# GLU weights of the first tile loaded in row pieces of 8 KB, with TensorE multiplying zeros between the pieces, in an eight-core decoder layer

## What was changed

- The GLU weights of all four column blocks come in eight pieces, one for each kc: 128 rows of 8 KB (1 MB). Four staging places; pieces 4 to 7 are issued when DVE and POOL have narrowed the piece four before. DVE narrows two of the four 512-column parts of each piece, POOL the other two; ACT narrows nothing.
- The loads of x for tiles 1 and 2 stand behind all pieces on SP.
- `head` opens seven banks (gg 0 to 3 and gv 0 to 2 of tile 0) and does, for each kc, one matmul into each; between two kc PE does five matmuls with zeros into an otherwise unused bank (`idle_turns(5)`), and six behind each of the transposes 5, 6, 7 of tile 0.
- The order of stage 1 is tile by tile. The transposes of tile 1 stand behind j 6 and j 7 of tile 0, four each; the row steps of tile 1 stand between the evacuations of tile 0's `gv` 0 to 4; tiles 2 and 3 follow the same pattern as the later ones.
- POOL: slots 7 and 10 arrive within stage 1; slots 11, 12, 13 behind a wait for both first `a_load`s, ahead of the first taps.
- Stage 2: s 5, s 6 and s 7 stand one place earlier among the `gb` jobs; the w_o steps stand four among `zb` and four among `yb`; `moments` stands within the third `v` chunk and L995 ahead of `uf` 5 to 7.

```diff
-WO_PLACES = [("zb", 1), ("zb", 4), ("zb", 7), ("v", 1), ("v", 3), ("u", 2), ("u", 4), ("yb", 3)]
+WO_PLACES = [("zb", 1), ("zb", 3), ("zb", 5), ("zb", 7), ("yb", 0), ("yb", 1), ("yb", 2), ("yb", 3)]
...
-UNITS = [(0, 0), (1, 0), (0, 1), (1, 1)] + [(i, h) for i in range(2, NT) for h in range(2)]
+HEAD = [("gg", 0, j) for j in range(4)] + [("gv", 0, j) for j in range(3)]
...
+    if i == 0:
+        return [(1, 4 * (j - 6) + k) for k in range(4)] if j >= 6 else []
+    k = 2 * (j - 3)
...
+        jobs += [("gb", i, 0), ("s", i, 5), ("s", i, 6), ("gb", i, 1), ("s", i, 7), ("gb", i, 2), ("gb", i, 3)]
...
+            def idle_turns(n):
+
+                for _ in range(n):
+                    pe.matmul(sbank[:, :], ones_bf[:, :], sg[3], start=True, stop=True)
+
+            def head():
+
+                filled = [begin(*key) for key in HEAD]
+                for kc in range(8):
+                    pe.wait_ge(d_w, 2 * kc + 2)
+                    pe.wait_ge(a_hT, kc + 1)
+                    for bank, (kind, _, j) in zip(filled, HEAD):
+                        last = pe.matmul(bank[:, :], slot(0 if kind == "gg" else 1)[:, kc, j * 128:(j + 1) * 128],
+                                         hT[0][:, kc, :], start=(kc == 0), stop=(kc == 7))
+                        if kc == 7:
+                            last.then_inc(pe_job, 1)
+                    if kc < 7:
+                        idle_turns(5)
+                channels(begin("gv", 0, 3), slot(1), 3, hT[0])
...
             for kc in range(5, 8):
                 transpose(0, kc)
-            first_half()
-            for unit in UNITS[1:]:
-                glu(*unit)
+                idle_turns(6)
+            for i in range(NT):
+                glu(i)
...
+            dve.memset(sg[3], 0.0)
...
+            for kc in range(8):
+                dve.wait_ge(l_w32[kc], 16)
+                for k, cb in ((0, 2), (1, 0)):
+                    dve.tensor_copy(out=slot(k)[:, kc, :], in_=w32[kc % 4][:, cb * T:(cb + 1) * T]).then_inc(d_w, 1)
...
-            for q in range(2, NT):
-                if q == 2:
-                    places = [(0, k) for k in (4, 5, 5, 6, 6, 7, 7, 7)]
-                elif q == 3:
-                    places = [(2, k) for k in (0, 0, 1, 1, 1, 2, 2, 2)]
+            for q in range(1, NT):
+                if q == 1:
+                    places = [(0, k) for k in (0, 1, 1, 2, 2, 3, 3, 4)]
...
+            for kc in range(8):
+                pool.wait_ge(l_w32[kc], 16)
+                for k, cb in ((2, 3), (3, 1)):
+                    pool.tensor_copy(out=slot(k)[:, kc, :], in_=w32[kc % 4][:, cb * T:(cb + 1) * T]).then_inc(p_w, 1)
...
-            pool.wait_ge(l_hr[0], 128)
-            arrive(7, 10, 11, 12, 13)
+            for k in range(2):
+                pool.wait_ge(l_ap[k], 16)
+            arrive(11, 12, 13)
             pool.wait_ge(l_cwp, 16)
             pool.wait_ge(pe_job, at[("gv", NT - 1, 7)] + 1)
             for g in range(NSLOT):
                 taps(g)
...
+            for kc in range(8):
+                if kc >= 4:
+                    sp.wait_ge(d_w, 2 * (kc - 4) + 2)
+                    sp.wait_ge(p_w, 2 * (kc - 4) + 2)
+                sp.dma_start(out=w32[kc % 4], in_=win_d[kc * 128:(kc + 1) * 128, 0:4 * T]).then_inc(l_w32[kc], 16)
             x_load(1)
-            sp.wait_ge(a_w, 4)
-            sp.wait_ge(d_w, 4)
-            block32(2)
-            sp.wait_ge(pe_job, at[("ada", 0)] + 1)
-            block32(3)
             x_load(2)
```

More of the change, by code:

```diff
@@ L52, in bank_jobs @@
     jobs = [("tr", 0, kc) for kc in range(5)] + [("ada", 0), ("ada", 1)] + [("tr", 0, kc) for kc in range(5, 8)]
-    jobs += [("gg", 0, j) for j in range(4)] + [("gv", 0, j) for j in range(4)] + [("tr", 1, kc) for kc in range(8)]
-    for i, h in UNITS[1:]:
-        for j in range(4 * h, 4 * h + 4):
+    jobs += HEAD + [("gv", 0, 3)]
+    for i in range(NT):
+        for j in range(4 if i == 0 else 0, 8):
             jobs += [("gg", i, j), ("gv", i, j)]
@@ L299, in build_nc @@
     stat_buf = lambda key: {"x": 6, "v": 0, "o": 2}[key[0]] + key[2] % {"x": 4, "v": 2, "o": 4}[key[0]]
-    sg_groups = [("gg", NT - 1)]
+    sg_groups = [("gg", i) for i in range(NT)]
     for _i in range(NT):
@@ L359, in stepwise, with glu @@
                 last.then_inc(pe_job, 1)
[L361 to L376, removed]
+            def glu(i):
+                if i >= 2:
                     pe.wait_ge(a_hT, 8 * i + 8)
-                if (i, h) == (0, 1):
-                    pe.wait_ge(p_w, 20)
-                for j in range(4 * h, 4 * h + 4):
+                elif i == 0:
+                    head()
+                    pe.wait_ge(p_w, 16)
+                for j in range(4 if i == 0 else 0, 8):
                     if (i, j) == (1, 0):
@@ L568, in sg_free @@
                     act.wait_ge(sg_reader[kind], 8 * i + j - 3)
-                else:
+                elif (kind, i) != ("gg", 0):
                     k0, i0 = sg_groups[sg_groups.index((kind, i)) - 1]
                     act.wait_ge(sg_reader[k0], 8 * i0 + j + 5)
[L573 to L577, removed]
             act.wait_ge(d_init, 1)
             act.activation(out=sg[0][:, 0:1], in_=neghalf[:, 0:1], func=AF.Sigmoid)
-            act.wait_ge(l_w32[0][0], 16)
-            for kc in range(4):
-                act.activation(out=slot(0)[:, kc, :], in_=w32[0][0][:, kc, :], func=AF.Identity).then_inc(a_w, 1)
             act.wait_ge(d_ada, 2)
@@ L988, in mix @@
                     uf(k)
-                    if k in (2, 4):
-                        wo_at(i, ("u", k))
-                for k in range(5, 8):
-                    uf(k)
                 if i == NT - 1:
@@ L995, in mix @@
                     dve.tensor_copy(out=mrow, in_=job("mt")[0:64, 0:128]).then_inc(d_mr, 1)
+                for k in range(5, 8):
+                    uf(k)
                 for j in range(8):
```

140 lines of the change are left out of this document (49 added, 91 removed).

## The program it belongs to

```python
mod = c @ w_ada + b_ada;  shift, scale, gate = split(mod, 3)
h = rmsnorm(x, g_pre) * (1 + scale) + shift
p = h @ w_in        # eight blocks of 1024 columns
a = p[A_VAL] * sigmoid(p[A_GLU])                     # GLU
y = silu(layernorm(causal_depthwise_conv31(a)))
y_a = (y * silu(p[A_SILU])) @ w_conv_out
v = layernorm(gelu(p[B_V]));  s = tril(w_s) v + b    # per head, chunks of 128 positions
y_b = (gelu(p[B_U]) * s * silu(p[B_SILU])) @ w_sgu_out
m = sigmoid(p[G_A]) * y_a + sigmoid(p[G_B]) * y_b
out = rmsnorm(x + gate * (m @ w_o), g_final)
```

## Where the time went without the edit

| | us |
|---|---|
| median of 3 runs | 1454.17 (1452.66 to 1472.92) |
| profiled execution, its own time | 1465.2 |
| span of its slowest core (core 0) | 1463.6 |
| spans of all cores | 1432.3 to 1463.6 |
| PE busy on core 0 | 1350.2 (92% of the span) |
| DVE, ACT, POOL busy | 774.4, 477.6, 205.3 |

### One profiled run, no edit

One profiled execution on the slowest core, in us unless ns is written; L12 is line 12 of the kernel. 1 busy time (PEld: TensorE's weight loads), 2 busy tenths in 40 slices (PEclk: granted clock), 3 DMA queues, 4 the chain that ended last, 5 costly groups with the idle time before them and its releaser, 6 DMA issues.

```text
span 1463.6 us, 20813 instructions; the slowest of 8 cores (1432.3 to 1463.6 us)
## 1 busy us (share of the span) xinstructions
PE 1350.2 (92%) x6729; PEld 650.1 (44%) x6863; DVE 774.4 (53%) x1413; ACT 477.6 (33%) x798; POOL 205.3 (14%) x202
## 2 busy tenths in 40 slices
PE   3599999993899999999999898989999999999997
PEld 1244445541445454545444454544444444444443
DVE  2344544410655646474746556455665665655644
ACT  0222223322324242333323242424434334334332
POOL 0131211111301212121212011110000000000000
PEclk8889999997899999999999999999999999999999
DMA  9964878559514192736534352476335444453331
GB/s 306 255 223 143 152 161 163 130 108 156 110 37 109 16 153 42 132 64 119 97 84 87 74 119 45 116 246 185 82 135 142 143 148 116 155 162 101 143 117 58
DMA packets 220473, 187.77 MB, mean 128 GB/s; under 512 B 137488, under 2 KB 189008, under 8 KB 215120
## 3 DMA queue, kind: packets, MB, share of 16 engines
q1 hardware_dynamic: 198976, 161.80, 40.0%
q0 software_dynamic: 16784, 18.35, 10.3%
q10 hardware_dynamic: 4608, 6.29, 1.5%
HBM read 152.31 MB, written 58.75 MB: 144 GB/s over the span
## 4 chain that ended last, share of the span: by engine, by line
PE 84%; DVE 5%; DMA 4%; SPq 3%; issue 3%; ACT 0%; POOL 0%; DVEq 0%; ACTq 0%; POOLq 0%
PE ps L319 63%; PE ps L325 8%; PE ps L334 7%; PE ps L472 3%; PE ps L343 2%; SPq L1257 2%; DVE sb_t L974 2%; DMA sb_W<-a_d 2%; DMA sb_us<-x 1%; DMA a_d<-sb_ms 1%; DVE sb_us L969 1%; PE ps L431 1%; SPq L1254 1%; PE ps L484 1%; DVE sb_us L981 0%
## 5 line engine op out<-in xcount | busy, mean ns | idle before, releaser
L319 PE MATMUL ps<-sb_hT,sb_W 128*128 128x512 bf16 x2980 | 700.0, 383 | 15.0 <-DVE sb_t L974 2.9
L319 PEld LDWEIGHTS ps<-sb_hT,sb_W 128*128 128x128 bf16 x3056 | 298.3, 99 | 347.2 <-issue 39.4
L1099 POOL TENSOR_TENSOR sb_small<-sb_small,sb_neghalf 128x1 f32<-128x1 f32 x96 | 72.5, 755 | 862.3 <-DVE sb_small L1031 466.3
L1109 POOL TENSOR_TENSOR sb_W<-sb_E,sb_xs 128x768 bf16<-128x768 bf16 x64 | 100.4, 1588 | 296.9 <-PE ps L472 292.9
L319 PE MATMUL ps<-sb_us,sb_W 128*128 128x512 bf16 x501 | 115.4, 379 | 12.7 <-DVE sb_us L981 9.6
L319 PE MATMUL ps<-sb_W 128*128 128x512 bf16 x502 | 120.6, 386 | 0.6
L319 PE MATMUL ps<-sb_aT,sb_W 128*128 128x512 bf16 x502 | 120.3, 388 | 0.7
L334 PE MATMUL ps<-sb_W,sb_t 128*128 128x512 bf16 x499 | 115.5, 384 | 0.8 <-DVE sb_aT L881 0.2
L881 DVE TENSOR_SCALAR sb_aT<-ps,sb_cols 128x256 bf16<-128x256 f32 x128 | 55.7, 479 | 105.3 <-PE ps L472 104.9
L1004 DVE SCALAR_TENSOR_TENSOR sb_ms<-ps,sb_sg 128x512 bf16<-128x512 f32 x56 | 38.3, 691 | 91.9 <-PE ps L319 91.2
L319 PEld LDWEIGHTS ps<-sb_us,sb_W 128*128 128x128 bf16 x512 | 49.4, 98 | 74.7 <-issue 16.3
(11 more groups left out here) (121 smaller groups left out, 1376.0 us busy)
## 6 DMA issues: line engine op xcount, KB each, us to landing
sb_xs<-x SPq DMA_DIRECT2D x16, 512.0 KB, 10.6
sb_W<-w_ada SPq DMA_DIRECT2D x8, 1024.0 KB, 21.3
hT_d<-sb_hT SPq DMA_DIRECT2D x8, 1024.0 KB, 7.9
sb_W<-w_in POOLq DMA_DIRECT2D x8, 1024.0 KB, 18.6
sb_hT<-hT_d SPq DMA_DIRECT2D x64, 128.0 KB, 4.3
y_d<-sb_aT SPq DMA_DIRECT2D x16, 512.0 KB, 4.2
mb_d<-sb_ms SPq DMA_DIRECT2D x64, 128.0 KB, 2.4
sb_W<-y_d SPq DMA_DIRECT2D x8, 1024.0 KB, 14.1
```

The source lines that it names most:

```text
L319: last = pe.matmul(bank[:, :], w[:, kc, lc * 128:(lc + 1) * 128], src[:, kc, :], start=(kc == 0), stop=(kc == 7))
L1099: pool.tensor_tensor(out=rstd1[k][:, :], in0=tmp1[k][:, :], in1=neghalf[:, 0:1], op=ALU.pow).then_inc(p_pow, 1)
L1109: pool.tensor_tensor(out=o, in0=E8.ap().unsqueeze(1).unsqueeze(3).to_broadcast([128, 2 * NQ, 8, NP]), in1=cwp6[:, g, :, :].unsqueeze(2).to ...
```

## Expected

PE bounds the kernel, so only its idle time and slow clock can be given back. Head -4.5, rest of stage 1 -5, border -18 and stage 2 -9 sum to -36.5: median 1454.17 to 1418 us, range 1402 to 1446.

## On the chip

Change in run time: -2.6%.

The median after is 1413.87 us (1413.53 to 1441.45, four runs), that of before beside it 1453.41 (1449.31 to 1472.92). The ratio is 0.9736, with an interval from 0.9709 to 0.9763: faster by 39.5 us by the medians. The forecast was 36.5 less and 1418.0. In some executions of either kernel the cores of one die were granted a lower clock (in one of before, 1695.08 us, about 0.81); the medians count such executions and the ratios do not, so the two can differ by about 1 us.

The account below looks back on a forecast made before the run.

Parts of the forecast that it names:

- The sum: Whole kernel: head, rest of stage 1, border and stage 2 together give -36.5 us, median 1454.17 to 1418.
- The border, -18: Between stages 1 and 2: quieter transfers start the first convolution 22 to 24 us behind the last gv; -18 us (-8 to -21).
- The rival of POOL's wait: Border: two loads take 24 us with taps behind them, so only 6 to 8 us gained; 1429, chance 0.18.
- Stage 2, -9: Tiles 5 and 6 give back 5.5 us of PE idleness, the last tile 3.5; -9 us (-4 to -12).
- The head, -4.5: Start of stage 1: tile 1 begins at 91 us instead of a comparable 95.7; -4.5 us.
- the zeros: Head: zero products delay kc 7 by 1.4 us (66.3 instead of 64.9) and keep PE's clock from falling.
- The reason for the fast pieces: Head: weights in 8 KB rows come at 332 GB/s against 254 in 2 KB rows, 3.1 us a piece.
- The rule that I had weighed against the row: Head weights: 2 KB and 8 KB rows nearly alike; as rival, pieces at 254 GB/s give 1427, chance 0.16.
- DVE as the next to be late: Head: DVE's evacuations and row steps end at 82.7 us, leaving PE 2.8 us idle before tile 1's transposes.
- The rest of stage 1, -5: Waits at tiles 2 and 3 (4.85 us) vanish with the later tiles' pattern; -5 us (-3 to -6).
- The clock, the rival of the other side: Last stage and stage 1: denser PE lowers the slow die's granted clock; at 0.05 lower 1470 us, chance 0.10.

Follow-up runs that it names:

- run 8: Kernel before with only the stage 2 edits (w_o step places, s jobs, moments, copy of job mt): 1440.54 us against 1453.33, ratio 0.9917.
- run 6: Kernel before with only POOL's new arrivals at the border of stages 1 and 2: 1434.92 us against 1453.33, ratio 0.9868.
- run 1: Kernel after without any zero products: 1407.28 us against after's 1413.87, ratio to before 0.9684.
- run 2: Kernel after without the five zero products between pieces, keeping the six behind each of transposes 5 to 7: 1407.23 us, ratio to before 0.9697.
- Run 3: Kernel after with each 1 MB weight piece loaded by four transfers with 2 KB rows instead of one with 8 KB rows: 1414.02 us, ratio to before 0.9731.
- Run 4: Kernel before with x of tile 1 loaded behind all four column blocks; two executions, read for landings only; 1466.05 us profiled, not used.
- run 7: Kernel after with POOL building the first five taps ahead of its wait for both a_loads: 1404.67 us, ratio to before 0.967.

## Looking back

### Why the prediction came out near, point by point

**The sum.** Forecast -36.5, measured -39.5. The parts alone make 18.4 + 12.8 + 6.5 = 37.7, so they are additive to within the intervals. That the total came out closer than its terms is luck: one fell short, others exceeded.

**The border, -18.** Alone 18.4, taken out of the whole 19.8. The mechanism was that of the forecast: quiet transfers, then POOL's issues and taps as the last to come; 20.5 us behind the last `gv` for 22 to 24, and 5.1 us of idleness for 7.5, since the write took 2.90 and not 4.5, the load 10.52 and not 12 to 14. Slots 11 to 13 came in time.

**The rival of POOL's wait** was half true. The wait did take a place on the path, as both forecast and rival had it, but it did not eat the gain. Its price was mis-sized: I counted idleness, 6.5 to 8.5 us; idle were 5.1, and taking it away gave 9.2 (7.0 on the mean of the cores), of which 2.3 are products behind it at the lower level of the clock. The sum also left out the longer wait for ACT behind the convolutions, up to 2.6 us for 0.8.

**Stage 2, -9.** Alone 12.8 (8 to 16); the forecast's own range ended at 12. The waits for `sg`, `varT` and `wos` went, and the idleness at `us` fell to 1 us a tile, as forecast; the s jobs' order brought nothing that shows. I had kept 1.5 back for new waits, and run 8 shows none; the waits for `t` (3.0 to 0.7 on core 6), which I had not counted, fell as well.

**The head, -4.5, is the step that failed.** Tile 1 starts at 95.0 on the mean of the cores, against a comparable 94.6 before (95.1 in run 6): nothing. The mis-sized term was the zeros. I put them at 1.4 us; runs 1 and 2 show 6.6 for those between the pieces (4.2 and 3.8 at the start of tile 1, on the mean of the cores). Two inputs were wrong. The head began at 54.4 on core 6 and not at 48.1, because the modulation's transposes began at 43.90, not at 40.87 (in before they lie between 40.9 and 44.2 on the eight cores, and I had read the earliest), and because the first transposes and zeros ran at the lower level, six zeros in 2.77 us. With a late start no piece is ever waited for, and then every zero takes its time from PE: 7 x 5 x 0.216 = 7.6, of which the waits of runs 1 and 2 give some back. The sum of the forecast said so itself ("the zeros are not skipped when the data is"), and took the earliest possible start. The zeros were to hold the clock between the pieces; run 1 shows that it held there without them on all cores, with 0.4 to 2 us of idleness between groups of seven products, and run 2 one core of eight on which it did not, for 1.3 us.

**The reason for the fast pieces** is not shown, though their pace was near (2.86 us for 3.1). I read 332 against 254 GB/s as rows of 8 KB against 2 KB. Run 3 shows 3.22 us a piece with 2 KB, so the length of the rows is worth some 10%. The rule that I had weighed against the row, and turned into a rival, was near right about the row length; the rival's conclusion (pieces at 254) was not. Run 4 shows that x behind the old blocks made the last one 2.5 us late, but also that without x they moved no more bytes a microsecond (245 against 251 GB/s). What is left is the shape of the old blocks, which no run tests by itself. In the kernel after, too, x of tile 1 is issued right behind the last piece (54.4 us on core 6) and shares the queue with the last two, which came 4.0 and 2.7 us behind the one ahead, where the earlier ones had 2.5 to 3.0.

**DVE as the next to be late** was right: 2.3 us of idleness ahead of tile 1's transposes for 2.8, and the same 2.27 in run 1, where all of it comes earlier. So what ends last there is DVE's chain behind the head. The casts took DVE 1.18 us a piece, for 1.5.

**The rest of stage 1, -5.** The waits at tiles 2 and 3 are gone, as forecast. It brought more: PE runs out of work at the border 8 to 10 us earlier, and the head is not in it. What I had left out is the wait at tile 2's transposes, 1.73 us in run 6 (core 0), below:

```profile
110.91 1.06 PE L343 MATMUL ps<-sb_cst,sb_xs 128*128 128x128 f32 x8 [1.73 <-DVE sb_xs L766]
126.32 13.97 PE L319 MATMUL ps<-sb_hT,sb_W 128*128 128x512 bf16 x64 [1.36 <-ACT sb_hT L562]
144.17 0.66 PE L343 MATMUL ps<-sb_cst,sb_us 128*128 128x128 f32 x2 [3.88 <-DVE sb_vn L766]
```

The three make 7.0 us. The clock of 0.93 from 130 to 150 us on core 0 of before, 1.00 after, is another 20 x 0.07 = 1.4. Both together give 8.4. So stage 1 as a whole came near its forecast (-9.5) with the two terms wrong in opposite ways; alone, it shows only 6.5, since the old border took some back.

**The clock, the rival of the other side.** Refuted: with PE denser on all eight cores, the granted clock rose, to 1.00 in stage 2 and between 0.988 and 0.995 over the spans. The Trainium skill (TensorE: Matmul & The Clock Gate, Seeing it yourself) has a die with three dense cores held at 13/16; no stretch of stage 2 on core 6 shows it, while the die at about 0.81 named with the result stood there.

### What to carry to other kernels

A filler that keeps an engine warm costs time as soon as the data is not late; before it is put in, look whether the clock falls at all in gaps of that size, and start the count at the latest possible begin, not at the earliest. Where an idle time is taken away, or left, count what follows it at the clock that it leaves behind: here 5.1 us of idleness were worth 7.0 on the mean of the cores and 9.2 on the slowest. When a transfer is slow, compare both the times at which it lands and the bytes that were moved: here what stood behind it in the queue changed the landings and not the rate. And an added wait belongs behind the work on its engine that others wait for, not ahead of it.

### What the hardware showed unexpectedly

DVE is slowed by POOL not only in products of two operands but also in plain copies. The copy at L916 on core 6 after, once beside the taps and once without:

```profile
343.51 3.64 DVE L916 COPY sb_t<-sb_hT 128x1024 bf16<-128x1024 bf16 x1
...
352.02 0.42 DVE L916 COPY sb_t<-sb_hT 128x1024 bf16<-128x1024 bf16 x1
```

POOL's taps ran from 335.43 to 346.86 there. In run 7 the same copy began at 336.74, and POOL came back to its taps only at 337.21; it took 0.71 us. The Trainium skill (GPSIMD Engine Reference, Key points) states that the two engines share their interfaces to SBUF, with contention for DVE's instructions in a two-port mode or with two inputs. The 3.64 against 0.42 us fit it if this copy, which has one input, ran in such a mode, which no run here shows. The casts of the head were slowed less by POOL's casts: two in 1.18 us, and one pair of after in 0.76 when POOL had finished first.
